# Neighbourhood attention with the probabilities as the stationary operand

## The edit

The operands of the product change places. A block of 128 queries of PT (the probabilities, keys on the partitions) becomes the stationary operand, and V with a 65th column of ones (of flags, in the masked copies) moves past it. So queries lie on the partitions of the result, 8 accumulators of 65 columns lie in banks 6 and 7, and each query has its sum beside its outputs. VectorE takes the reciprocal of 8 columns and multiplies in two halves, one a bank. qO then holds the outputs with queries on the partitions. New items "t" turn them back by TensorE against the identity, 16 tiles of 4 matmuls a layer, even tiles evicted by ScalarE, odd ones by VectorE, into kT, from which the output projection reads. Tiles 0 to 5 stand among the last three steps, 6 and 7 ahead of the projection's first group, 8 to 15 in its first groups.

```diff
@@ -127,8 +127,6 @@
     for n, it in enumerate(stream):
         u, k = it[2:]
         if n + 3 < len(stream):
-            if n % 5 == 3:
-                out.append(("nl", l, u))
             out.append(stream[n + 3])
         if u > 0 and k == 0:
             held.append(("nv",) + it[1:])
@@ -136,17 +134,25 @@
         out += held + [("nv",) + it[1:]]
         held = []
         if k == 4:
-            if u == 15:
-                out.append(("nl", l, u))
             out.append(("ne", l, u))
             if u + 4 < 16:
                 out.append(("bt", l, u + 4))
-    return [("bt", l, 2), ("bt", l, 3)] + out, []
+        j = 2 * (n - 77)
+        if j >= 0:
+            out += [("t", l, j), ("t", l, j + 1)]
+    return [("bt", l, 2), ("bt", l, 3)] + out, [[("t", l, 8), ("t", l, 9)]] + [[("t", l, j)] for j in range(10, 16)]
+
+
+def t_unit(j):
+
+    return 2 * j if j < 8 else 2 * (j - 8) + 1
 
 
 def o_order(l, late):
 
     groups = [[("o", l, m, hf)] for hf in range(2) for m in range(8)]
+    if is_na(l):
+        groups[0] = [("t", l, 6), ("t", l, 7)] + groups[0]
     extra = {i: [] for i in range(16)}
     for i, items in enumerate(late):
         extra[i] += items
@@ -259,12 +265,13 @@
 
 
 NA_PARTS = {
-    0: [(0, 0, 512, "c", False)],
-    1: [(0, 0, 512, "c", False)],
-    2: [(0, 0, 256, "g0", True), (256, 256, 256, "g3", True)],
-    3: [(0, 0, 128, "ex", True), (0, 128, 256, "g1", True), (256, 384, 128, "g1", False)],
-    4: [(256, 384, 128, "ex", True), (128, 0, 128, "g2", False), (256, 128, 256, "g2", True)],
+    0: [(b, 128 * b, "c") for b in range(4)],
+    1: [(b, 128 * b, "c") for b in range(4)],
+    2: [(0, 0, "g0"), (1, 128, "g0"), (2, 256, "g3"), (3, 384, "g3")],
+    3: [(0, 0, "ex"), (1, 64, "ex"), (0, 128, "g1"), (1, 256, "g1"), (2, 384, "s1")],
+    4: [(2, 384, "ex"), (3, 448, "ex"), (1, 0, "s2"), (2, 128, "g2"), (3, 256, "g2")],
 }
+T_BANK = (4, 5, 0, 1, 2, 3, 4, 5) + (4, 5) * 4
 
 
 def build_program():
@@ -374,8 +381,8 @@
         h1T = work[:, 0:32 * NT].rearrange("p (c t) -> p c t", c=32)
         V1d = work[:, 0:8320].rearrange("p (t h e) -> p t h e", t=8, h=8)
         Vsd = work[:, 8320:18720].rearrange("p (t h e) -> p t h e", t=10, h=8)
-        V1n = work[:, 128:8320].rearrange("p (t h e) -> p t h e", t=8, h=16)
-        Vsn = work[:, 8320:16512].rearrange("p (t h e) -> p t h e", t=8, h=16)
+        V1n = work[:, 0:8448].rearrange("p (t h e) -> p t h e", t=8, h=16)
+        Vsn = work[:, 8448:16896].rearrange("p (t h e) -> p t h e", t=8, h=16)
         kX = work[:, 16896:18944].rearrange("p (h c n) -> p h c n", h=2, c=8)
         kT = work[:, 18944:27136].rearrange("p (c t) -> p c t", c=8)
         PT = [work[:, 27136 + i * 1024:27136 + (i + 1) * 1024] for i in range(6)]
@@ -421,6 +428,7 @@
         onesb = sb("onesb_sb", (128, 128), BF16)
         bonesb = sb("bonesb_sb", (128, 128), BF16)
         rropeb = sb("rropeb_sb", (128, 128), BF16)
+        nrz = [sb("nrz%d" % i, (128, 8), F32) for i in range(2)]
         erz = [sb("erz%d" % i, (128, 8), F32) for i in range(2)]
         ess = [sb("ess%d" % i, (128, 8), F32) for i in range(2)]
         ps = es.enter_context(nc.psum_tensor("ps", [128, 4096], F32))
@@ -443,8 +451,8 @@
         sd_mm, ex_d, av_d, ed_c, ed_u, ed_s, ed_t, ed_q, ed_ss, ed_ln, ed_rs, ed_on, ed_tr, ot_d = [
             sem(k) for k in ("sd_mm", "ex_d", "av_d", "ed_c", "ed_u", "ed_s", "ed_t", "ed_q", "ed_ss", "ed_ln", "ed_rs",
                              "ed_on", "ed_tr", "ot_d")]
-        sn_mm, add_n, ex_n, av_n, en_ln, en_rz, ot_n = [
-            sem(k) for k in ("sn_mm", "add_n", "ex_n", "av_n", "en_ln", "en_rz", "ot_n")]
+        sn_mm, add_n, ex_n, av_n, en_rz, ot_n, t_mm, t_act, t_dve = [
+            sem(k) for k in ("sn_mm", "add_n", "ex_n", "av_n", "en_rz", "ot_n", "t_mm", "t_act", "t_dve")]
         o_mm, o_dve = sem("o_mm"), sem("o_dve")
         f1_mm, f1_relu, f1_sq, f2_mm, f2_dve = [sem(k) for k in ("f1_mm", "f1_relu", "f1_sq", "f2_mm", "f2_dve")]
         y_st = sem("y_st")
@@ -463,6 +471,13 @@
 
             na = (3, 3, 2)[b]
             return ps[:, (4 + b) * 512:(4 + b) * 512 + na * 130].rearrange("p (a n) -> p a n", n=130)[:, :, 0:129]
+
+        def acc_n(a):
+
+            return ps[:, (6 + a // 4) * 512 + (a % 4) * 65:(6 + a // 4) * 512 + (a % 4) * 65 + 65]
+
+        def oT(l):
+            return kT if is_na(l) else qO
 
         def nsq_slot(l, w, c, hf):
 
@@ -572,8 +587,11 @@
                         for b in range(2):
                             e.dma_start(out=Vsn[:, b, :, 0:64], in_=cv_d[l, b].rearrange("p (h e) -> p h e", h=16)) \
                                 .then_inc(att_ld, 16)
-                        e.memset(work[:, 0:64], 1.0)
-                        e.tensor_copy(out=work[:, 64:128], in_=flagb[:, 0:64]).then_inc(ones_ok, 1)
+                        e.memset(V1n[:, :, :, 64:65], 1.0)
+                        for i in range(2):
+                            ins = e.tensor_copy(out=Vsn[:, 4 * i:4 * i + 4, :, 64:65],
+                                                in_=flagb[:, 0:64].rearrange("p (t h e) -> p t h e", t=4, h=16))
+                        ins.then_inc(ones_ok, 1)
                     else:
                         for b in range(2):
                             e.dma_start(out=Vsd[:, 8 + b, :, 0:128], in_=cv_d[l, b].rearrange("p (h e) -> p h e", h=8)) \
@@ -682,7 +700,8 @@
                         e.wait_ge(q_ln, count("qn", it))
                     if w == 1 and hf == 0:
                         if is_na(l):
-                            e.wait_ge(ot_n, 16 * (l // 2 + 1))
+                            e.wait_ge(t_act, 8 * (l // 2 + 1))
+                            e.wait_ge(t_dve, 8 * (l // 2 + 1))
                         else:
                             e.wait_ge(ed_c, 48 * (l // 2 + 1))
                     if (l, w, hf) == (0, 0, 1):
@@ -833,48 +852,57 @@
                         e.wait_ge(v_bf, 16 * l + 8 + n % 80 // 5)
                         e.wait_ge(v_ex, 16 * (l // 2) + 8 + n % 80 // 5)
                     e.wait_ge(ex_n, n + 1)
-                    for sums in (True, False):
-                        if k == 0 and U >= 1:
-                            e.wait_ge(en_ln if sums else ot_n, U)
-                        for out0, col, w, blk, every in NA_PARTS[k]:
-                            for p in range(2):
-                                head = 2 * c + p
-                                if blk == "c":
-                                    V = Vsn[:, k, head]
-                                elif blk == "ex":
-                                    V = Vsn[:, 2 + h, head]
-                                elif every:
-                                    V = V1n[:, 4 * h + int(blk[1]), head]
-                                else:
-                                    V = Vsn[:, 3 + 2 * h + int(blk[1]), head]
-                                if sums:
-                                    V = work[:, 0:64] if every else work[:, 64:128]
-                                rows = slice(64 * p, 64 * p + 64)
-                                dst = ps[rows, 3072 + 512 * sums:3584 + 512 * sums]
-                                src = PT[n % 80 % 6][:, p * 512 + col:p * 512 + col + w]
-                                if blk == "ex":
-                                    ex0 = 64 if h == 0 else 0
-                                    dst = dst[:, out0:out0 + 256].rearrange("p (b n) -> p b n", b=2)[:, :, ex0:ex0 + 64]
-                                    src = src.rearrange("p (b n) -> p b n", b=2)
-                                else:
-                                    dst = dst[:, out0:out0 + w]
-                                ins = e.matmul(dst, V, src, start=k == 0, stop=k == 4, skip_group_check=True)
+                    for b, col, blk in NA_PARTS[k]:
+                        if k == 0 and b % 2 == 0 and U >= 1:
+                            e.wait_ge(ot_n, 2 * U - 1 + b // 2)
+                        for p in range(2):
+                            head = 2 * c + p
+                            if blk == "c":
+                                V = Vsn[:, k, head]
+                            elif blk == "ex":
+                                V = Vsn[:, 2 + h, head]
+                            elif blk[0] == "g":
+                                V = V1n[:, 4 * h + int(blk[1]), head]
+                            else:
+                                V = Vsn[:, 3 + 2 * h + int(blk[1]), head]
+                            dst = acc_n(2 * b + p)
+                            src = PT[n % 80 % 6][:, p * 512 + col:p * 512 + col + (64 if blk == "ex" else 128)]
+                            if blk == "ex":
+                                dst = dst[64:128] if h == 0 else dst[0:64]
+                            ins = e.matmul(dst, src, V[:, 0:65], start=k == 0 and b % 2 == 0 and p == 0, stop=k == 4,
+                                           skip_group_check=True)
                     ins.then_inc(av_n, 1)
```

(58 more changed lines are left out.)

## What the kernel has to compute

```python
s_win = jnp.einsum('brjqhd,brjkhd->bhrjqk', qg, kg).astype(jnp.float32) * scale + bias[None]
s_win = jnp.where(mask[None, None, None], s_win, NEG_INF)
s_ctx = jnp.einsum('brjqhd,bkhd->bhrjqk', qg, kc).astype(jnp.float32) * scale
p = jax.nn.softmax(jnp.concatenate([s_win, s_ctx], axis=-1), axis=-1)
o = (jnp.einsum('bhrjqk,brjkhd->brjqhd', p[..., :nw].astype(v.dtype), vg)
     + jnp.einsum('bhrjqk,bkhd->brjqhd', p[..., nw:].astype(v.dtype), vc))
...
ys = ys + ms[2] * (os_ @ w_o_na[i])
```

## Where the time went without the edit

| | before |
|---|---|
| median of 3 runs | 2039.05 us |
| profiled execution, its own time | 2039.16 us |
| span of the profile, slowest core | 2037.6 us (all cores 2024.1 to 2037.6) |
| mean granted clock of that core | 0.986 |
| first neighbourhood layer, 699.0 to 798.6 us | PE busy 74.12, VectorE 65.96, ScalarE 94.12 us, clock 0.98 |
| second neighbourhood layer, 1681.0 to 1782.0 us | PE busy 74.85, VectorE 67.26, ScalarE 95.78 us, clock 0.97 |
| products, line 861, 715 to 789 us (487 matmuls) | 38.4 us busy, 3.2 us in 6.15 |

### Its profile

One profiled execution on the slowest core, in us unless ns is written; L12 is line 12 of the kernel. 1 busy time (PEld: TensorE's weight loads), 2 busy tenths in 40 slices (PEclk: granted clock), 3 DMA queues, 4 the chain that ended last, 5 costly groups with the idle time before them and its releaser, 6 DMA issues.

```text
span 2037.6 us, 36342 instructions; the slowest of 8 cores (2024.1 to 2037.6 us)
## 1 busy us (share of the span) xinstructions
PE 1887.2 (93%) x13052; PEld 932.5 (46%) x13052; DVE 960.0 (47%) x1461; ACT 1128.0 (55%) x1660; POOL 313.4 (15%) x423
## 2 busy tenths in 40 slices
PE   1797999999999878999999899999999997799999
PEld 1244666444444434444444366644444443344444
DVE  1684555633134466533148655574312536663311
ACT  2577998632028797632048799964300779963200
POOL 1452111000005300000025311100000450000000
PEclk8899999999999999999999899999999999999999
DMA  9587555286447851385455676645743586224451
GB/s 183 131 166 167 105 103 105 42 136 113 83 71 166 201 205 63 63 146 103 81 98 128 166 129 100 96 78 98 131 83 63 134 188 218 103 42 85 86 115 45
DMA packets 53768, 235.37 MB, mean 116 GB/s; under 512 B 9952, under 2 KB 10080, under 8 KB 31072
## 3 DMA queue, kind: packets, MB, share of 16 engines
q0 software_dynamic: 27824, 160.53, 45.3%
q1 hardware_dynamic: 25776, 72.51, 10.0%
HBM read 350.55 MB, written 37.75 MB: 191 GB/s over the span
## 4 chain that ended last, share of the span: by engine, by line
PE 71%; ACT 12%; issue 6%; DVE 5%; DMA 5%; DVEq 0%; POOL 0%; ACTq 0%; SPq 0%; POOLq 0%
PE ps L902 22%; PE ps L888 21%; PE ps L703 8%; ACT work L987 7%; PE ps L876 5%; PE ps L766 5%; PE ps L710 4%; PE ps L748 2%; DMA slab<-w_qk 2%; ACT work L1005 1%; PE ps L672 1%; DMA nk<-work 1%; DMA slab<-w_ada 1%; DVE rsn_osb L1190 1%; ACT tw L1019 1%
## 5 line engine op out<-in xcount | busy, mean ns | idle before, releaser
L888 PE MATMUL ps<-hT,slab 128*128 128x512 bf16 x2048 | 446.5, 379 | 2.8 <-ACT hT L946 2.8
L902 PE MATMUL ps<-work,slab 128*128 128x512 bf16 x2048 | 443.2, 379 | 0.0
L987 ACT ACTIVATE work<-ps 128x1024 bf16<-128x1024 f32 x320 | 305.1, 1024 | 26.9 <-PE ps L748 26.5
L902 PEld LDWEIGHTS ps<-work,slab 128*128 128x128 bf16 x2048 | 200.4, 98 | 241.6
L888 PEld LDWEIGHTS ps<-hT,slab 128*128 128x128 bf16 x2048 | 199.4, 98 | 242.6 <-issue 4.6
L703 PE MATMUL ps<-hT,slab 128*128 128x512 bf16 x1024 | 245.6, 383 | 16.9 <-DMA slab<-w_qk 15.7
L766 PE MATMUL ps<-work 128*128 128x129 bf16 x2560 | 205.6, 223 | 4.4 <-issue 3.5
L1212 DVE SCALAR_TENSOR_TENSOR xT_sb<-ps,modT,xT_sb 128x512 f32<-128x512 f32 x64 | 48.0, 751 | 303.9 <-PE ps L902 303.9
L766 PEld LDWEIGHTS ps<-work 128*128 128x128 bf16 x2560 | 148.8, 98 | 77.3 <-issue 70.3
L935 ACT ACTIVATE sqs<-xT_sb 128x512 bf16<-128x512 f32 x70 | 43.9, 630 | 250.1 <-DVE xT_sb L1212 225.9
L703 PEld LDWEIGHTS ps<-hT,slab 128*128 128x128 bf16 x1024 | 100.1, 98 | 139.9 <-issue 23.9
(11 more groups left out here) (131 smaller groups left out, 2119.9 us busy)
## 6 DMA issues: line engine op xcount, KB each, us to landing
slab<-w_fc POOLq DMA_DIRECT2D x64, 1024.0 KB, 8.7
slab<-w_ada POOLq DMA_DIRECT2D x48, 1024.0 KB, 9.7
slab<-w_qk POOLq DMA_DIRECT2D x16, 1024.0 KB, 10.6
nk<-work SPq DMA_DIRECT2D x64, 256.0 KB, 4.2
nv<-vst SPq DMA_DIRECT2D x64, 256.0 KB, 3.8
tabs<-bias SPq DMA_DIRECT2D x16, 1024.0 KB, 6.4
hT<-bias SPq DMA_DIRECT2D x16, 1024.0 KB, 5.0
slab<-w_v POOLq DMA_DIRECT2D x8, 1024.0 KB, 9.6
```

The source lines that it names most:

```text
L888: ins = e.matmul(bank(n % 4), slab(it)[:, kc * 512 + (f % 4) * 128:kc * 512 + (f % 4) * 128 + 128], h3[:, kc, half(hf)], start=kc == 0, st ...
L902: ins = e.matmul(bank(g % 4), slab(it)[:, kc * 128:(kc + 1) * 128], h1T[:, kc, half(hf)], start=kc == 0, stop=kc == 31)
L987: e.activation(out=PT[(n % 160 + 4) % 6], in_=ps[:, 1024 * (n % 2):1024 * (n % 2) + 1024], func=AF.Exp, scale=0.125)._wait_ge(sd_mm, n + 1 ...
```

## A guess before measuring

The prediction took a loop from one unit's fifth exponential to the next to bound the neighbourhood layers' period. 2039 us less 34 for the shorter loop plus 7 for transposes and the later projection gave 2012 us, range 2003 to 2025.

## Timing with the edit

Faster: a run takes 1.1% less time than it did.

The changed kernel takes 2014.28 us (median of 4 runs, 2013.74 to 2017.04), the kernel before 2037.41 (median of 4). The ratio is 0.9888, 95% interval 0.9872 to 0.9903: 23 us faster.

A forecast was written before the change was run, and what follows sets the result against it.

The forecast's parts named there:

- The loop as what sets the period: Neighbourhood layers: fifth exponential, last products, normalisation and two bias adds set the unit's period, falling from 6.15 to about 5.1 us.
- the reciprocal with its wait: Normalisation in the loop: a reciprocal of 8 columns replaces two ScalarE steps of 1.3 us, estimated at 0.2 us.
- ScalarE isn't idle much in between: Between fifth exponentials of successive units before the change: ScalarE has little idle time, but a loop sets the 6.15 us period.
- ScalarE and VectorE as the next limits: Per unit after the change: ScalarE alone needs 4.85 us, VectorE about 4.7, so neither stops the loop reaching about 5.1.
- A narrow product at 30 to 35 ns: Products of probabilities and values: 44 matmuls of 65 columns a unit, each taking 30 to 35 ns.
- the last ten: Last group of ten products of a unit, inside the loop: about 0.5 us instead of 0.63.
- The gain in the attention: Two neighbourhood layers: 1.05 us saved times 16 units times 2 layers, 34 us.
- The transposes: 64 added transposing matmuls a layer at 58 ns: 3.7 us, of which some 1.2 hide in the last steps.
- waiting for evictions: Output projection start: it waits for the last of four evictions on each engine, about 1.2 us more.
- The sum: Whole kernel: 2039 less 34 plus 7, giving 2012 us.
- The way to a slower end: TensorE falls to 1.2 GHz, its work doubles to 6.8 us a unit, kernel about 2067 us; chance of slower 0.04.

## Review

### Why the prediction was right

It gave 2012 us in 2003 to 2025, and the kernel took 2014.28.

**The main cause.** The kernel is faster because the logarithm and the exponential of the sums, two ScalarE steps with 1.3 us between the last products of a unit and its multiplication, are gone. A unit takes 5.11 us instead of 6.15. The kernel before with just these two steps left out, and its wide products kept, took 4.94 us a unit and 2002.27 us in all. The turned operands are only the way to be rid of them without leaving the division out: with queries on the partitions, the sums of a unit fit into 8 columns, and a reciprocal of 0.21 us on VectorE does.

**The loop as what sets the period: right, but only half of it.** The prediction said that the period of a unit is the way from one fifth exponential over the last products, the normalisation and the bias adds to the next, and forecast 5.1 us; it was 5.11. Its terms by themselves give 5.0: the reciprocal with its wait was put at 0.2 us and took 0.28, and the last products were put at 0.5 and took 0.58. A wait of 1.04 us on GpSimd in the same place, with nothing added to ScalarE, gave 6.23 us where the clock was near full, so the length counts by itself. What the prediction passed over with "ScalarE isn't idle much in between" is that ScalarE stood almost at its limit as well: it was busy 39.14 of 40 us before. The same two steps put back as load, with nobody waiting for them, gave 6.0 us on average and 2036.72 us, with ScalarE at work for 5.8 us of a unit and the clock at 0.77, so up to 0.2 us of it may be the clock's. Loop (6.15) and load (5.8 to 6.0) were nearly tied, and this kernel, in which the steps are out of the loop but still on ScalarE, won nothing over the kernel before (ratio 1.0014).

**ScalarE and VectorE as the next limits: right.** Forecast were 4.85 and 4.7 us of work a unit. Measured were 38.20 and 34.72 us in 40, which is 4.9 and 4.4 us in 5.11. The kernel stands close to its next limit: without the steps and with wide products it ran into it at 4.94 us with ScalarE busy 39.41 of 40.

**A narrow product at 30 to 35 ns: right for most.** Eight in a row took 0.42 us with a single one at 0.19, so 33 ns from start to start; the last ten, four of which load only 64 columns, took 0.58, which is 43 ns each, and the forecast was 0.5. Sixteen matmuls of one column took 0.54 us with a single one at 0.16, so 25 ns from start to start. The Trainium skill, TensorE: Matmul & The Clock Gate, section "Wait — 56ns, not 53.3ns?", says that the distance from start to start never falls below about 25 ns however few columns move; the trace agrees, with these 25 ns. Little of the products' cost lies in the loop: all of them issued twice made a settled unit 0.35 us longer, though they are 44 matmuls. The kernel took 2034.58 us so, 20 more, and half of that came from single long units whose cause stays open.

**The gain in the attention: 34 us forecast, 29.2 measured.** Layer 1 became 15.0 and layer 3 14.2 us shorter to the start of the projection (medians of 8 cores). This term was counted as 16 periods a layer, but a period lies between two units, and there are 15: 15.6 us. The projection's later start, about 0.8 us a layer, is in the measured figure as well; without it the gain is 30.8 us, 3.2 short of the forecast.

**The transposes: 3.7 us a layer forecast, 2.85 measured.** In the projection's stretch they added 2.05 us (0.22 a tile of four, so 55 ns a matmul, as forecast from the 129-column products), and 0.8 before it. The forecast had 2.5 us of transposes in the open and 1.2 us of waiting for evictions; measured, tiles 6 and 7 and the wait for evictions fit together into the 0.8 us and 0.14 us in the first group. Over both layers that is 5.7 us, where 7.4 were forecast, so this miss makes up for half of the one before: that the total came so close is in part luck. Without any transposes the kernel took 2009.49 us.

**The sum.** Per core 25.1 us were gained where 27 were forecast. From the slowest core before to the slowest one after, which are two different cores, it was 24.5 in the profiled executions. The slowest one after lost 6.2 us to long first units, 4.5 of them in two waits for a late bias table and a late store of keys; the kernel before lost at most 0.5 us a layer so. That term wasn't in the prediction.

**The way to a slower end, a falling TensorE clock: it didn't happen, but it was near.** After the change the clock was 1.00 in the attention at 5.11 us a unit. With a wait of 1.04 us in the loop it was 0.54, and most units took 6.7 to 6.9 instead of 6.23 us; with both ScalarE steps back in the loop it was 0.67 and the kernel took 2073.42 us, 35 more than before the change. The kernel before, with wide products and 6.15 us a unit, held 1.00.

### What to carry to other kernels

In a software pipeline over several engines, measure the period of a unit first and follow one unit's result round to where the next one waits for it; then add up each engine's work in a period. Where the two are close, as here with 6.15 and about 6 us, a step must leave both the loop and the busy engine; shrinking it, from 512 columns of sums to 8, and giving it to an engine with slack does both. Look at the granted clock whenever a change leaves TensorE waiting more: a wait of 1.04 us in this loop cost 1.6 to 1.8 us a unit, the rest of it through the clock.

### What the runs showed of the hardware

TensorE's clock fell to its 1.2 GHz level for much of the attention although no single wait of it was longer than 1.4 us in the run with the GpSimd step (720 to 760 us, core 0) and 1.6 us in the run with both ScalarE steps back. In the kernel before, waits of up to 0.94 us at the same place, and wide products between them, left it at 1.00. With the two steps as load alone and narrow products, the longest wait was 0.99 us, hardly longer, and the clock was 0.74; the changed kernel, with narrow products and no wait above 0.48 us, had 1.00. The Trainium skill, TensorE: Matmul & The Clock Gate, section "A second HAM failure mode: psum-queue depth-cycling", describes short idle times between groups of matmuls that make the clock swing between its two levels; the trace agrees, with clock means of 0.54 to 0.74 in stretches of 40 us and of 0.98 and 0.52 in two units in a row. The narrow products seem to have a part, since waits of nearly the same length left the clock at 1.00 with wide ones; but this isn't shown, as no run has wide products with the longer loop.

The end of a phase can cost clock too. With the transposes taken out, the projection began at the low level and its first 11 us ran at 0.79, so of the 2.05 us that the transposes had cost in that stretch the median core gave 1.25 back in slower matmuls.
